# A hybrid S5, convolution and expert backbone: the pair of experts with 128 slots moved from second to third place

**Trace summary.** The page is one execution under the profiler, slowest core; times in us unless marked ns, Lnnn a source line. Parts: engine busy times, 40 slices in busy tenths (PEclk is TensorE's granted clock), DMA queues, the critical chain, the costliest instruction groups (busy, mean ns, idle before and its releaser), DMA issues.

```text
span 1701.4 us, 25806 instructions
## 1 busy us (share of the span) xinstructions
PE 1615.8 (95%) x10912; PEld 929.6 (55%) x10912; DVE 644.9 (38%) x1528; ACT 359.4 (21%) x791; POOL 75.3 (4%) x148
## 2 busy tenths in 40 slices
PE   6999999989999999998998989899999999999997
PEld 3665457778888864443785755333443443334344
DVE  5987973664454511408589353000010001000101
ACT  4334452320111100003647342100010000000102
POOL 2210100000000030000011010000000000000000
PEclk9999999999999999999999989999999999999999
DMA  8503643534433253226143549999999999999995
GB/s 316 161 13 113 230 118 99 143 105 130 118 99 100 57 77 95 68 99 247 51 125 100 143 190 364 416 412 412 405 412 413 412 399 412 412 411 405 411 412 214
DMA packets 181843, 396.35 MB, mean 233 GB/s; under 512 B 34243, under 2 KB 104491, under 8 KB 164570
## 3 DMA queue, kind: packets, MB, share of 16 engines
q1 hardware_dynamic: 176352, 391.23, 62.8%
q0 software_dynamic: 4112, 3.34, 1.3%
q10 hardware_dynamic: 1258, 0.07, 0.0%
HBM read 389.36 MB, written 1.05 MB: 229 GB/s over the span
## 4 chain that ended last, share of the span: by engine, by line
PE 83%; DMA 8%; DVE 3%; ACT 2%; SPq 1%; issue 1%; ACTq 0%; DVEq 0%
PE ps L1237 81%; PE ps L1240 3%; DMA work<-in_moe_w_gate_dram 2%; DMA norms<-in_moe_w_gate_dram 2%; DMA arena<-in_moe_w_up_dram 2%; SPq L656 1%; DMA arena<-in_w_in_dram 1%; DMA arena<-in_moe_w_gate_dram 1%; DVE norms L2255 0%; ACT dg L821 0%; DVE arena L2272 0%; ACT work L812 0%; ACT work L813 0%; DVE hT L2277 0%; ACT work L989 0%
## 5 line engine op out<-in xcount | busy, mean ns | idle before, releaser
L1237 PE MATMUL ps<-arena,work 128*32 128x256 f32 (+6 forms) x4540 | 590.9, 479 | 14.2 <-DMA arena<-in_moe_w_up_dram 8.6
L1237 PEld LDWEIGHTS ps<-arena,work 128*32 128x32 f32 (+2 forms) x4540 | 265.5, 124 | 312.0 <-issue 242.5
L1237 PE MATMUL ps<-arena 128*128 128x256 f32 (+1 forms) x992 | 291.1, 447 | 8.0 <-DMA arena<-in_w_in_dram 5.1
L1237 PEld LDWEIGHTS ps<-arena 128*128 128x128 f32 x992 | 202.2, 206 | 86.5 <-issue 51.4
L1237 PE MATMUL ps<-work,arena 128*128 128x256 f32 (+2 forms) x784 | 242.3, 466 | 1.3 <-DVE work L2646 1.3
L1237 PE MATMUL ps<-work 128*64 128x64 f32 (+12 forms) x2332 | 224.5, 325 | 11.6 <-DVE work L2611 6.7
L2812 DVE TENSOR_TENSOR work<-work,ps 128x768 f32<-128x768 f32 (+4 forms) x26 | 18.6, 727 | 514.3 <-PE ps L1237 514.3
L1237 PEld LDWEIGHTS ps<-work 128*64 128x64 f32 (+6 forms) x2332 | 157.7, 150 | 71.3 <-issue 57.1
L1237 PEld LDWEIGHTS ps<-work,arena 128*128 128x128 f32 (+1 forms) x784 | 140.4, 190 | 94.4 <-issue 83.2
L1157 ACT ACTIVATE work<-ps 128x512 f32<-128x512 f32 (+3 forms) x35 | 17.7, 506 | 445.4 <-PE ps L1240 445.4
L1237 PE MATMUL ps<-apad,dg 64*64 64x512 f32 (+1 forms) x384 | 67.5, 490 | 9.2 <-ACT dg L821 6.1
(11 more groups left out here) (395 smaller groups left out, 1194.4 us busy)
## 6 DMA issues: line engine op xcount, KB each, us to landing
arena<-in_moe_w_down_dram SPq DMA_DIRECT2D x66, 1024.0 KB, 17.4
arena<-in_moe_w_up_dram SPq DMA_DIRECT2D x54, 1024.0 KB, 18.2
arena<-in_w_ada_dram SPq DMA_DIRECT2D x23, 2048.0 KB
arena<-in_moe_w_gate_dram SPq DMA_DIRECT2D x46, 1024.0 KB, 16.2
arena<-in_moe_w_up_dram SPq DMA_DIRECT2D x26, 768.0 KB, 16.6
arena<-in_moe_w_gate_dram SPq DMA_DIRECT2D x22, 768.0 KB, 16.2
norms<-in_moe_w_down_dram SPq DMA_DIRECT2D x13, 1024.0 KB, 16.0
arena<-in_w_in_dram SPq DMA_DIRECT2D x6, 2048.0 KB
```

What stands on the lines that cost most here:

```text
L1237: return pe.matmul(o, lhs, rhs, start=start, stop=stop)
```

**Timings so far.**

- median of three runs: 1698.63 us (1695.44 to 1702.79)
- the profiled execution: 1703.25 us
- its span: 1701.4 us
- mean granted clock of TensorE: 0.986
- PE busy: 1615.8 us (95%)
- DVE, ACT, POOL busy: 644.9, 359.4, 75.3 us
- DMA: 396.35 MB, mean 233 GB/s

**Computes.**

```python
def moe_swiglu(h, w_router, b_router, w_gate, w_up, w_down):
    logits = (h @ w_router).astype(jnp.float32) + b_router.astype(jnp.float32)
    top_v, top_i = lax.top_k(logits, TOP_K)
    top_w = jax.nn.softmax(top_v, axis=-1)
    gates = jnp.sum(jax.nn.one_hot(top_i, N_EXPERTS, dtype=jnp.float32) * top_w[..., None], axis=-2)
    out = jnp.zeros(h.shape, h.dtype)
    for e in range(N_EXPERTS):
        out = out + gates[..., e:e + 1] * swiglu(h, w_gate[e], w_up[e], w_down[e])
    return out
```

**Change tried.** Two entries of the list of pairs change places, and with them everything that is built from it: the order of items on PE, the order in which SP fetches the weights, and which pair's copies and spreads come at which place.

```diff
-        PAIRS = [(SET_AT, 4), (0, 6), (2, 5), (3, TINY)]
+        PAIRS = [(SET_AT, 4), (2, 5), (0, 6), (3, TINY)]
         LAST = PAIRS[-1][0]
         items = []
         for a, b in PAIRS[:-1]:
```

**Predicted.** The stream of weights was taken to bound the kernel until 1224 us and PE afterwards. 168.0 - 156.9 - 0.9 gave +10.2 us on the median 1698.63, so 1708.8 us, range 1701 to 1713.5.

**Outcome.** New time over old: 1.0072, so slower.

The changed kernel takes 1714.47 us (median of six runs, 1708.52 to 1716.25) beside 1700.27 us for the kernel before in the same session (six runs). The ratio, taken over all the runs, is 1.0072, with a 95% interval of 1.0056 to 1.0089: 12.2 us slower, between 9.5 and 15. The prediction had 10.2 us slower. The profiled execution took 1714.54 us and its span is 1712.8, 11.4 us more than that of before. The two medians themselves lie 14.2 us apart, for the runs of either kernel scatter with the granted clock: in the last session (experiment 6) those with a mean clock up to 0.988 had medians of 1703.4 and 1715.1 us, those above it 1698.9 and 1710.5, which is 11.7 us between the kernels in either group.

A forecast was written before the change was run, and what follows sets the result against it.

The forecast's parts named there:

- What bounds the kernel: Experts stage: the stream of weights sets the pace until 1224 us, PE afterwards to the end.
- The counts, SP's queue, the copies and the spreads: Experts stage: same instructions and DMAs, only moved with their experts; copies beside matmuls, spreads within each pair's time; cost 0.
- The second pair: (2, 5) from 1224.3 us: stream-bound, 168.0 us against 156.9 of PE work, ending at 1392.3, PE idle some 11 us.
- The bounds given: Stream beside (2, 5) at 425 to 402 GB/s: the pair takes 162.8 to 172.1 us, change +5.0 to +14.3 us.
- The third pair: (0, 6) starts with no backlog and takes the same 183.7 us, ending at 1576.0 where the boundary was 1564.96.
- The last stage: Behind the pairs: 127.2 us to the last matmul loses 0.9 us of waits, becoming 126.3; PE ends at 1702.3.
- The time itself: Whole kernel: median forecast at 1708.8 us, from the three-run median 1698.63 us.
- The signs: Trace: products at about 1392, 1576 and 1669 us, some 11 us of waits beside (2, 5), stream ending at about 1680.
- The rule against it: Skill's weight-load share of PE, 37% and 38%: PE bound in neither stretch, so the change would be worth 0.
- Nothing changes: Whole kernel: if the stream sets the end, order is free; 1698.6 us, chance 0.12.
- The full ring: Last stage: with at most 12 blocks out, stream falls back by up to 4 us; 1712.8 us, chance 0.06.
- Faster: Beside (2, 5), 1224 to 1392 us: quicker stream shrinks the loss, sign changing at 438 GB/s; chance 0.04.

The follow-up runs named there:

- experiment 6: The changed kernel measured once more, with nothing further changed: 1714.89 us, ratio 1.0077 to the kernel before.
- the faster stream: Half of the columns of each down block not fetched: 1687.31 us in the kernel before, 1686.14 us in the changed kernel.
- the cut: Six of eight second-bank matmuls of rank 0's gate and up left out: kernel before 1700.48 us, changed kernel 1702.79 us.
- experiment 5: Kernel before without six of eight second-bank matmuls of rank 0's gate and up, its remaining matmuls cut in four: 1703.22 us, ratio 1.0011 to kernel before.
- a ring of 8: At most 8 weight blocks out in place of 12: kernel before 1709.96 us, changed kernel 1712.65 us.

**Why the prediction was right.**

*What bounds the kernel.* Stream up to 1224 us, PE behind it: held. Adding PE work behind the heavy pair cost 8 us of 9.4, and removing 25.8 us of it within the heavy pair gained nothing, as a backlog that is worked off must have it. The backlog can be counted in the kernel before by the weights that came in, from 1224.31 to 1408.04 and from 1408.04 to 1564.96:

```profile
q1 hardware_dynamic: 18114, 75.02, 101.9%
```

```profile
q1 hardware_dynamic: 15683, 64.16, 101.9%
```

A pair has 69.2 MB, so 5.8 MB came in ahead of PE beside (0, 6), and 5.0 of them were worked off beside (2, 5). The prediction's 15.7 and 11.1 us left 4.6 us of backlog behind the third pair; by these bytes it was 0.8 MB, about 2 us at 410 GB/s. The prediction's own rows pointed that way, for PE waits for a block again soon behind 1565.

*The counts, SP's queue, the copies and the spreads*, all at nothing: held. With the faster stream nothing hid them, and the orders came out equal.

*The second pair*, 168.0 us: this is the term that was mis-sized. It measured 169.6, 169.7 and, with the cut, 169.6. The 168.0 lay between the 413 GB/s of a clean stretch and the 410 of whole pairs; the whole pairs were right, and a pair took 0.8 us more on top (experiment 5). The bounds given, 162.8 to 172.1, held it. *The third pair*, 183.7: 183.8. *The last stage*: 1.2 us gained where 0.9 were expected. The sum with the measured terms is 12.7 - 1.2 = +11.5, and the two profiles differ by 11.4; the ratios say 12.2 and 13, and both intervals hold this and, near their lower end, the forecast's 10.2.

*The time itself.* 1708.8 us was forecast, in a range of 1701 to 1713.5, and the median is 1714.47, 1 us above the range. The three runs that it stood on had a median of 1698.63, the six runs of the session 1700.27, 1.3 us is the mis-sized sum (11.5 in place of 10.2), and the rest is the scatter described with the result; as an increase, the range reached from 2.4 to 14.9 us and holds the measured one. The increase was met by the sum; how near the time itself came depends on which runs were drawn.

*The signs.* The ends of the pairs came at 1393.8 and 1577.6 (1392 and 1576 forecast), that of the last item at 1670.5 (1669), PE's waits beside (2, 5) at 9.6 us (11). One sign failed: the stream was to end at 1680 as before and ended some 5 us later, for it was held back behind 1520 us (385 GB/s in 1520 to 1535, 350 in 1640 to 1655), where PE waited for no block.

*The rule against it.* The share of weight loads, 37% and 38%, did not tell the stretch where PE sets the pace from the one where it waits. In the changed kernel the pair (2, 5) has 62.52 of 170 us, 37%, where PE waits, as much as in the kernel before where it did not. The rows of waits told the two apart, and the experiments side with them.

*The rivals.* Nothing changes: fell, PE's tail behind the stream was not fixed, and grew from 11 us to 18. The full ring: its sign was seen (350 GB/s; issue to landing of the last stage's down blocks at 6.7 us), its price wasn't, and a ring of 8 added none. Faster: the stream gave 410 GB/s, far from the 438 at which the sign changes.

**What to carry to other kernels.**

Where two resources are both nearly full, the order of work is part of the price: sum, from each point at which the consumer still waits, what it has left to do, and place phases in which it is slower than the stream ahead of those in which it is faster. Slack ahead of a surplus is lost in waits; slack behind it pays it back, but only as far as the buffers between the two can hold what has been fetched meanwhile. This is shown here for one stage of one kernel. No version here beats the kernel before; moving rank 3's stage ahead of a light rank's, to shrink the last backlog as well, was not tried.

**What was not expected of the hardware.**

Two things. With 6 blocks out in place of 12, the order of after, which should not have minded, loses 9 us. 5 of them come before the second pair, for 2.1 MB less of the weights are in by 1060 us; 1.5 come in the second pair, which takes 171.1 us at 407 GB/s in place of 169.6 at 410; why the last stage loses some 2 us more was not followed up. And the stream of weights keeps 410 to 411 GB/s between the ends of a pair whatever the matmuls beside it: with 536 or 1165 matmul records, and with 4 or 9 packets of instructions.
